# Hybrid decoder trunk on eight cores: squares added in pairs before the sum over partitions, pool projection ahead of keys and queries, copies of one bank kept on one engine

### Which function is being tuned?

```python
def rms_norm(x, g):
    xf = x.astype(jnp.float32)
    y = xf * lax.rsqrt(jnp.mean(xf * xf, axis=-1, keepdims=True) + RMS_EPS)
    return (y * g.astype(jnp.float32)).astype(x.dtype)

def swiglu(x, wg, wu, wd):
    return (jax.nn.silu(x @ wg) * (x @ wu)) @ wd

def trunk_layer(x, ...):
    h = x + 0.5 * rms_norm(swiglu(rms_norm(x, norm_g[0]), f1g, f1u, f1d), norm_g[1])
    u = rms_norm(h, norm_g[2])
    z = u @ w_in                     # split into q, k, v, ga, gb, pu
    ...
    attn = window_attention(q, k_ext, v_ext, sinks, pos0)      # 8 heads, 2 key heads, window 128
    g_ext = jnp.concatenate([conv_buf, ga * jax.nn.sigmoid(gb)], axis=1)
    conv = conv_module(g_ext, dw_w, dw_b, ln_g, ln_b, pw_w)    # depthwise, 31 taps, layer norm, 256 x 256
    p_ext = jnp.concatenate([pool_buf, pu], axis=1)
    pool = pool_mixer(p_ext, pos0, pool_w, pool_scale)         # trailing means over 2, 4, 8, 16
    mix = jnp.concatenate([attn, conv, pool], axis=-1) @ w_out
    h = h + rms_norm(mix, norm_g[3])
    y = h + 0.5 * rms_norm(swiglu(rms_norm(h, norm_g[4]), f2g, f2u, f2d), norm_g[5])
    return (y, k_ext[:, -WINDOW:], v_ext[:, -WINDOW:], g_ext[:, -(CONV_K - 1):], p_ext[:, -(POOL_MAX - 1):])
```

### Which lines change?

`pair` adds a row piece of squares to its neighbour on VectorE, in place and in bf16, four times for each norm; `stats` then reads pieces 0, 2, 4 and 6 only, 4 matmuls for each block in place of 8. In the projection the pool panel (panel 5) is computed first, no longer last. The key copies to `stg` move from ScalarE to VectorE, and the query copies to `qzS` from VectorE to ScalarE, so that each of these banks is read by one engine. In `norm_fin` the multiplications come behind one more `yield`. The scheduler's model now counts the wait for another reader of a PSUM bank, takes VectorE work as ready 1 us ahead of its queue in place of 1.5, and takes what is ready within 0.3 us for ready now, before 0.03; the layer norm task stands before attention in its list.

```diff
--- before.py
+++ after.py
@@ -35,6 +35,7 @@
 class Reg:
     def __init__(self, name, pending=None):
         self.name = name
+        self.psum = False
         self.lw = None
         self.rd = dict(pending) if pending else {}
         self.wt = 0.0
@@ -92,7 +93,7 @@
 
         for r in rd:
             add(r.lw)
-            if getattr(r, "psum", False):
+            if r.psum:
                 for s_, v_ in r.rd.items():
                     if s_ is not E.sem:
                         add((s_, v_))
@@ -261,6 +262,8 @@
         st = t
         for r in rd:
             st = max(st, r.wt)
+            if r.psum:
+                st = max(st, r.rt - 0.06)
         for w in wr:
             st = max(st, w.wt if en != "pe" else 0.0, w.rt)
         end = st + dur
@@ -311,6 +314,9 @@
         self.pe = 0.0
         self.main0 = None
 
+AHEAD = {"act": 1.5, "dve": 1}
+NOW = 0.3
+
 class Sched:
     def __init__(self, M, bank_time):
         self.M = M
@@ -330,7 +336,7 @@
         for r in regs:
             t = max(t, (r().wt if callable(r) else r.wt) + 0.25)
         for e in engs:
-            t = max(t, self.M.eng[e] - 1.5)
+            t = max(t, self.M.eng[e] - AHEAD[e])
         return t
 
     def run(self):
@@ -348,7 +354,7 @@
                     if k.grp is not None and k.grp.main0 is None:
                         k.grp.main0 = self.main_pe
                 t = self.ready(k.need)
-                key = (0, 0.0, self.rank(k), n) if t <= now + 0.03 else (1, t, self.rank(k), n)
+                key = (0, 0.0, self.rank(k), n) if t <= now + NOW else (1, t, self.rank(k), n)
                 if bkey is None or key < bkey:
                     best, bkey = k, key
             k = best
@@ -595,7 +601,7 @@
                 wst["issued"] = j + 1
                 wpos[j] = slot
                 if plan is None or j >= len(plan):
-                    M.dma("pool", [], [r_w[slot]], 0.55, 3.75)
+                    M.dma("pool", [], [r_w[slot]], 0.6, 3.75)
                     return
                 key, src, n = plan[j]
                 dma("pool", wslot[slot][:, 0:n], src, [], [r_w[slot]], d_w[slot], size=3.75)
@@ -618,13 +624,16 @@
             def wdone(s):
                 w_issue(s)
 
+            def pair(src, regs, d):
+                tt(src[:, d, :], src[:, d, :], src[:, d + 1, :], ALU.add, regs[d:d + 2], [regs[d]])
+
             def stats(src, regs, half):
                 out = []
                 for (b0, bn) in BLK:
                     pb, pr, pi = pa()
-                    for k in range(KC):
-                        mm(pb[:, 0:bn], onesm[:, :], src[:, k, b0:b0 + bn], k == 0, k == KC - 1,
-                           [regs[k], r_const], [pr], k == KC - 1)
+                    for k in range(0, KC, 2):
+                        mm(pb[:, 0:bn], onesm[:, :], src[:, k, b0:b0 + bn], k == 0, k == KC - 2,
+                           [regs[k], r_const], [pr], k == KC - 2)
                     out.append((pb, pr, pi, b0, bn))
                 rs, rr = rot("rstd", rstd, r_rstd)
                 for (pb, pr, pi, b0, bn) in out:
@@ -642,7 +651,11 @@
                         if d:
                             yield (r_x[s][d:d + 2], 0, ("act",))
                         act(xn[:, d:d + 2, :], xs[s][:, d:d + 2, :], AF.Square, r_x[s][d:d + 2], squares[d:d + 2])
-                yield (squares, 2, ())
+                        if d:
+                            pair(xn, squares, d - 2)
+                yield (squares[KC - 2:], 0, ("dve",))
+                pair(sqsrc, squares, KC - 2)
+                yield (squares[0:KC:2], 2, ())
                 rs, rr = stats(sqsrc, squares, False)
                 yield ([rr], 0, ("dve",))
                 regs = getregs()
@@ -654,7 +667,9 @@
                         yield ([], 0, ("dve",))
 
             def g_post(s, l, i, ob, r_ob, sq, r_sq, half, hook):
-                yield (r_sq, 2, ())
+                yield (r_sq[KC - 2:], 0, ("dve",))
+                pair(sq, r_sq, KC - 2)
+                yield (r_sq[0:KC:2], 2, ())
                 rs, rr = stats(sq, r_sq, half)
                 yield ([rr], 0, ("dve",))
                 for d0 in range(0, KC, 2):
@@ -697,6 +712,8 @@
             def g_down(l, wh):
                 for d in range(KC):
                     yield ([wpeek] + (r_h if d == 0 else []), 1, ())
+                    if d and d % 2 == 0:
+                        pair(sqF, r_sqF, d - 2)
                     w, rw, ws = wnext(wdn_d[l, wh, d], WSLOT, ("dn", l, wh, d))
                     for (b0, bn) in BLK:
                         if b0:
@@ -807,6 +824,28 @@
                     build()
 
                 def t_proj():
+                    yield ([wpeek] + C["xn"], 2, ())
+                    w5, rw5, ws5 = wnext(win_d[l, 5], 2048, ("in", l, 5))
+                    cpy(pu_g[:, :, 0:16], puh[:, l, :, :], [r_puh], [C["pu"]])
+                    for pc in range(2):
+                        if pc:
+                            yield ([], 2, ())
+                        for b in range(2):
+                            pb, pr, ip = proj(w5, rw5, pc * P, b)
+                            if b == 0:
+                                cpy(pu_g[:, pc, 16:288], pb[:, 0:272], [pr], [C["pu"]], nowaw=True)
+                            else:
+                                cpy(pu_g[:, pc, 288:528], pb[:, 0:240], [pr], [C["pu"]], nowaw=True)
+                                cpy(pus[:, pc, :, 16:24], pb[:, 240:272].rearrange("p (s t) -> p s t", s=4), [pr], [C[f"pus{pc}"]])
+                            pf(ip)
+                        if pc == 1:
+                            wdone(ws5)
+                    for pc in range(2):
+                        dma("sp", psn_d[l, g, :, pc], pus[:, pc, :, 16:24], [C[f"pus{pc}"]], [], d_pus)
+                    if lastp:
+                        dma("sp", pp_d[l], pu_g[:, :, 513:528], [C["pu"]], [], d_pp)
+                    else:
+                        cpy(puh[:, l, :, :], pu_g[:, :, 512:528], [C["pu"]], [r_puh])
                     for b in range(2):
                         yield ([] if b else [wpeek] + C["xn"], 1, ())
                         if b == 0:
@@ -816,10 +855,10 @@
                         for hi in range(2):
                             cpy(kz[hi * 64:(hi + 1) * 64, hi, b0:b0 + bn], pk[hi * 64:(hi + 1) * 64, 0:bn], [prk], [r_kz], nowaw=True)
                         if b == 1:
-                            act(stg[:, 0:32], pk[:, 240:272], AF.Copy, [prk], [r_stg[0]])
+                            cpy(stg[:, 0:32], pk[:, 240:272], [prk], [r_stg[0]])
                             dma("sp", ksn_d[l, g], stg[:, 0:32], [r_stg[0]], [], d_stg[0])
                             if lastp:
-                                act(stg[:, 128:256], pk[:, 112:240], AF.Copy, [prk], [r_stg[1]])
+                                cpy(stg[:, 128:256], pk[:, 112:240], [prk], [r_stg[1]])
                                 dma("sp", kp_d[l], stg[:, 128:256], [r_stg[1]], [], d_stg[1])
                         pf(ik)
                     for pi_ in range(2):
@@ -835,8 +874,8 @@
                                 else:
                                     act(qT[:, c, 272:512], pb[:, 0:240], AF.Copy, [pr], [r_qT], nowaw=True, scale=0.125)
                                     for hi in range(2):
-                                        ts(qzS[hi * 64:(hi + 1) * 64, hi * 4 + c, :], pb[hi * 64:(hi + 1) * 64, 240:272], 0.125, None,
-                                           ALU.mult, None, [pr], [r_qz], nowaw=True)
+                                        act(qzS[hi * 64:(hi + 1) * 64, hi * 4 + c, :], pb[hi * 64:(hi + 1) * 64, 240:272], AF.Copy,
+                                            [pr], [r_qz], nowaw=True, scale=0.125)
                                 pf(ip)
                         wdone(ws2)
                     for t in range(5):
@@ -857,28 +896,6 @@
                         pf(iv)
                         if t == 4:
                             wdone(ws)
-                    yield ([wpeek], 2, ())
...
                     A_xnM.recarve()
                     for n_ in ("cbf", "csq", "cs", "dbf0", "dbf1"):
                         C[n_] = A_xnM.reg(n_)
@@ -968,6 +985,7 @@
                 def norm_fin(out, n, q0):
                     act(Rt[:, 0:4 * n], Rt[:, 0:4 * n], AF.Ln, [r_Rt, r_const], [r_Rt], bias=zero1[:, 0:1])
                     act(Rt[:, 0:4 * n], Rt[:, 0:4 * n], AF.Exp, [r_Rt, r_const], [r_Rt], scale=-1.0, bias=zero1[:, 0:1])
+                    yield ([r_Rt], 0, ("dve",))
                     for hi in range(2):
                         pO, prO, iO = out[hi]
                         norm_mul(hi, pO, prO, n, q0)
@@ -982,14 +1000,14 @@
                         yield ([r_qT, r_kz], 4, ())
                         kk, PP = att_scores(j)
                         yield ([r_Rt], 0, ("act",))
-                        norm_fin(*prev)
+                        yield from norm_fin(*prev)
                         yield ([v[1] for v in PP.values()] + [r_V], 2, ())
```

(9 more changed lines are left out.)

### What did one profiled run look like?

How to read it: one execution, slowest core, us unless ns; L and a number is a source line. 1 busy time by engine, 2 the same in 40 slices (tenths; PEclk the granted TensorE clock), 3 DMA queues, 4 the chain that set the end, 5 groups by cost and what they waited for, 6 DMA issues and landing times.

```text
span 5195.2 us, 119423 instructions; the slowest of 8 cores (5183.6 to 5195.2 us)
## 1 busy us (share of the span) xinstructions
PE 5079.4 (98%) x44216; PEld 4213.7 (81%) x44216; DVE 2141.9 (41%) x4390; ACT 2497.1 (48%) x5114; POOL 670.8 (13%) x1237
## 2 busy tenths in 40 slices
PE   8999999999999999999999999999999999999998
PEld 6887887878878788788787878878888788887887
DVE  2444325453254422544225443254422644226442
ACT  3466335563355633556335563355633546336472
POOL 1111111111111111111111111111111111111110
PEclk9999999999999999999999999999999999999999
DMA  9787987878878788787997868878688776887867
GB/s 169 117 131 123 146 141 115 133 124 144 140 115 135 120 143 141 119 135 117 173 172 113 135 117 136 137 118 133 112 138 139 118 126 117 138 138 119 132 112 145
DMA packets 272081, 685.42 MB, mean 132 GB/s; under 512 B 111520, under 2 KB 119584, under 8 KB 271328
## 3 DMA queue, kind: packets, MB, share of 16 engines
q0 software_dynamic: 218512, 646.07, 77.3%
q1 hardware_dynamic: 52288, 30.52, 2.7%
q10 hardware_dynamic: 720, 1.21, 0.1%
HBM read 1312.50 MB, written 20.96 MB: 257 GB/s over the span
## 4 chain that ended last, share of the span: by engine, by line
PE 92%; DVE 3%; DMA 3%; issue 1%; ACT 1%; DVEq 0%; POOL 0%; ACTq 0%; POOLq 0%
PE pb L520 92%; DMA w<-win 1%; DVE gx L538 1%; DMA w<-wgu 1%; DVE dg L538 1%; DVE kz L535 1%; ACT Rt L529 0%; ACT L529 0%; DMA w<-wdn 0%; DMA x<-x 0%; DVE sg L544 0%; DVE gxs L535 0%; ACT sg L529 0%; DVE mixT L538 0%; ACT qT L529 0%
## 5 line engine op out<-in xcount | busy, mean ns | idle before, releaser
L520 PE MATMUL pb<-xnF,w 128*128 128x272 bf16 x22528 | 2648.6, 279 | 21.1 <-DVE mixT L538 8.6
L520 PEld LDWEIGHTS pb<-xnF,w 128*128 128x128 bf16 x22528 | 2199.7, 98 | 452.1 <-issue 33.0
L538 DVE TENSOR_TENSOR hT<-sg,pb 128x272 bf16<-128x272 f32 x1408 | 591.2, 436 | 1882.0 <-PE pb L520 1497.8
L520 PE MATMUL pb<-hT,w 128*128 128x272 bf16 x11264 | 1324.8, 279 | 1.2 <-DMA w<-wdn 0.9
L520 PEld LDWEIGHTS pb<-hT,w 128*128 128x128 bf16 x11264 | 1101.8, 98 | 204.5 <-issue 1.8
L529 ACT ACTIVATE sg<-pb 128x272 f32<-128x272 f32 x1472 | 558.4, 396 | 1234.4 <-PE pb L520 1089.6
L162 POOL DMA_DIRECT2D w<-wgu x704 | 372.2, 529 | 2946.3 <-PE pb L520 2911.7
L529 ACT ACT_TABLE_LOAD x409 | 524.7, 1283 | 141.3 <-PE pb L520 127.3
L529 ACT ACTIVATE sqF<-pb 128x272 bf16<-128x272 f32 x512 | 202.1, 395 | 685.5 <-PE pb L520 685.5
L520 PE MATMUL pb<-xnM,w 128*128 128x272 bf16 x2816 | 357.5, 290 | 62.2 <-ACT qT L529 47.2
L520 PEld LDWEIGHTS pb<-xnM,w 128*128 128x128 bf16 x2816 | 283.0, 101 | 130.2 <-issue 69.0
(11 more groups left out here) (103 smaller groups left out, 3127.6 us busy)
## 6 DMA issues: line engine op xcount, KB each, us to landing
w<-wgu POOLq DMA_DIRECT2D x704, 512.0 KB, 6.3
w<-wdn POOLq DMA_DIRECT2D x256, 704.0 KB, 9.1
w<-win POOLq DMA_DIRECT2D x96, 512.0 KB, 10.7
w<-wout POOLq DMA_DIRECT2D x64, 512.0 KB, 6.4
y<-x SPq DMA_DIRECT2D x32, 272.0 KB, 9.5
x<-x SPq DMA_DIRECT2D x28, 272.0 KB, 16.9
kso<-sk SPq DMA_DIRECT2D x4, 960.0 KB, 10.7
vso<-sv SPq DMA_DIRECT2D x4, 960.0 KB, 12.2
```

The lines of the kernel that those rows point to most:

```text
L520: op("pe", lambda e: e.matmul(out, lhsT=lhsT, rhs=rhs, start=start, stop=stop, **kw), rd, wr, mark=mark, cost=max(0.026, 0.0035 + free_siz ...
L538: op("dve", lambda e: e.tensor_tensor(out=out, in0=a, in1=b, op=o), rd, wr, nowaw=nowaw, cost=dcost(out))
```

### How fast was the old version?

| | |
|---|---|
| median of 3 runs | 5198.14 us (5195.63 to 5589.3) |
| the profiled execution | 5196.95 us, its span 5195.2 us |
| spans of the 8 cores in it | 5183.6 to 5195.2 us |
| granted TensorE clock of the 8 cores | 0.994 to 0.996 of full speed |
| PE busy | 5079.4 us (98%), 44216 matmuls |
| ScalarE (ACT) busy | 2497.1 us (48%) |
| VectorE (DVE) busy | 2141.9 us (41%), 4390 instructions |
| GpSimd (POOL) busy | 670.8 us (13%) |
| DMA queue 0 (the weights) | 646.07 MB, 77.3% of the 16 engines' span |
| chain that ended last | PE 92%, DVE 3%, DMA 3%, issue 1%, ACT 1% |

### What did the forecast say?

The prediction took TensorE, busy 5079.4 of 5195.2 us, to bound the kernel. It summed 5198 - 90 (sums) - 35 (query waits) + 5 (new waits) = 5078 us, 2.3% less, between 5052 and 5108.

### Faster or slower?

Faster: a run takes 2.6% less time than it did.

The changed kernel takes 5057 to 5060 us where the kernel before takes 5194 to 5198 us: the ratio is 0.9736, with a 95% interval of 0.9717 to 0.9755, so 2.6% or about 137 us less.

A forecast was written before the change was run, and what follows sets the result against it.

The forecast's parts named there:

- The matmuls of the sums: Sums over partitions on TensorE: halving 1536 matmuls against the constant tile removes 768, giving about 90 us back.
- its strongest other way: Additions lengthen VectorE's queue behind GLU, the 47 us wait moves to pool banks, weight waits grow 10: 5118 us; within 2%: 0.20.
- took the margin for a cost: Scheduler preferring work up to 0.3 us away: counted, together with later waits, as 5 us lost.
- The wait for the query copies: TensorE's 16 mixer waits for ScalarE's query copies, 47.2 us: one reader per bank gains 35 of 47 us.
- Part of the wait coming back at the pool banks: Pool banks, now first, are emptied by VectorE while still behind, so part of the 47 us may return there.
- The additions themselves: 384 added VectorE additions: at most 718 ns each, 276 us, mostly off the path; VectorE from 41% to about 47%.
- New waits: Later waits on TensorE, with the scheduler's preference for work up to 0.3 us away: 5 us lost.

### Why was the prediction right?

The prediction was 5078 us, 2.3% faster; the kernel takes 5057 to 5060 us, 2.6% faster (interval 2.4% to 2.8%). The main cause is twofold. Keeping each bank's copies on one engine took 16 stalls of TensorE and the low clock behind them away: that alone brings the kernel before from 5195 to 5124 us with TensorE's order unchanged. Halving the sums over partitions took 89.6 us of matmuls away, of which 80 us reach the end in the order of the changed kernel (5140.55 us without the additions, 5057 to 5060 with them). Between the two, the pool projection first and the scheduler's changes cost 16 us on top of the copies (5124 to 5141 us) as long as the additions are left out. That the time came out so near the forecast is in part luck: both the gains and the losses were forecast too small.

**The matmuls of the sums, forecast as 90 us.** Right in size: the three groups fell from 195.8 to 106.2 us. That they come off the time one for one was an assumption. In the order of the changed kernel it nearly holds, with 80 us; in the order of the kernel before it does not. With the additions alone on the kernel before, the time was 5201 to 5204 us, not 5107: the order then left the next unit's norm to the very end of `down`, TensorE waited 52.4 us in 94 places for normed pieces in place of 4.8 us in 8, and gate-up's matmuls took 31.5 us longer; in the gap looked at they ran at the lower clock. The prediction had set the condition "as long as nothing else begins to hold it up" and did not ask what could; its strongest other way looked behind GLU, while the exposed place was the switch from `down` to gate-up.

**What heals that.** The additions, the copies and the scheduler's margin at 0.3 us in place of 0.03, with nothing else of the change, give 5067 to 5070 us, within 12 us of the whole. In that kernel the mixer's output projection starts 49.8 us ahead of gate-up in the unit looked at, in place of 39.9 with the additions alone, so that the norm's sum again has matmuls behind it. Had the copies brought their 71 us and nothing else, the time would have been about 5131 us; the further 63 us come from the margin, or from the margin and the copies together. The two were not run apart, and how the scheduler comes to the other order was not followed through its single decisions. The prediction took the margin for a cost; with the additions in, it is most likely a gain.

**The wait for the query copies, forecast as 35 of 47 us.** The mechanism was right: ScalarE reads the key bank only after VectorE, which is behind with the GLU products, and the query copies stand behind that read. The size was off by a factor of two: the copies alone gave 71 us. The whole 47.2 us went, with them 18.5 us that matmuls at the lower clock had added, and some 6 us of other short waits. The other 7.6 us of the 26.1 that the group lost in the whole change came only with the rest of it: with the copies alone, four waits for projection weights had the lower clock behind them. The profile before had the sign of it: the projections' matmuls took 290 ns on average, where gate-up's, `down`'s and the output projection's, of the same shape, took 279.

By the Trainium skill ("TensorE: Matmul & The Clock Gate", Part 1: The HAM clock gate) the throttled state is the default and "activity releases the throttle". The traces agree where the clock fell: behind 11 of the 16 waits it was 0.50 to 0.63 over the next 3.5 us, and it was full again after some 3.5 us of work at one of them and 7 us at a gate-up start of the kernel with the additions alone. Behind the other five waits it never fell.

**Part of the wait coming back at the pool banks.** This was forecast as the 12 us not gained. In the whole change it did not come back. But the pool projection first, alone, is no neutral move: 5280 to 5284 us, 87 us slower, because, in the mixer looked at, its copies wait on VectorE for a transfer of old pool rows and the keys and queries stand behind them. The copies on one engine each cut this chain, since the query copies on ScalarE then wait for nothing of VectorE's. That the cut is what makes the move harmless is argued from the chain; the two together without the rest were not run.

**The additions themselves.** They were bounded at 718 ns each, 276 us, and took 439 ns each, 168.5 us; VectorE stands at 45%, below the forecast 47%. The Trainium skill ("VectorE: DVE Perf Modes", Rules for kernel authors) gives two-operand bf16 work in SBUF twice the element rate of the plain mode; the trace agrees in kind, with 439 ns for 544 bf16 elements against 718 ns for as many float ones.

**New waits, forecast as 5 us.** Too little: waits for gate-up weights grew by 12.6 us, for normed pieces by 9.1 us, all other waits together by 6.6 us, and gate-up's matmuls are busy 9.7 us longer. That is 33 us more loss than forecast. On the other side stand 58 us more gain: 12.2 us of the query wait, 26.1 us of slow matmuls in the projections, and 19.8 us of waits for projection weights and attention's products that the forecast left out. With 8.5 us that no row names, the time came out some 16 us better against the profile before than the forecast said, 18 to 21 us below its 5078.

### What carries over to other kernels?

Put a price on a stall of a few microseconds on TensorE together with the matmuls behind it, and look for it in the mean duration of the group that follows: a busy share of 98% contained 26 us here that came only from matmuls at the lower clock. Where a program makes two engines that read one PSUM bank wait for each other, the later one inherits the earlier one's backlog and hands it to everything behind it on its own queue; giving each bank one reader gave 71 us here and left the order of TensorE's work as it was. A saving on a busy engine counts only where its order still has work to cover the latency of the new chain, so judge such a change together with the schedule, and look at the places where one stage hands over to the next.

### What did the runs show of the hardware that was not expected?

Short gaps on TensorE brought its granted clock to the lower level, but not every time. In the kernel before, 11 of the 16 waits for the query copies (2.4 to 3.6 us) were followed by a clock of 0.50 to 0.63 over the next 3.5 us, and five (1.5 to 3.2 us) by 1.00; two gaps of the same 3.22 us ended in 0.55 in one place and in 1.00 in another. So the length of the gap alone does not settle it, and no run here shows what does. With the additions alone, a gap of 2.6 us followed by single matmuls 0.70 us apart had a clock of 0.50 behind it for some 7 us. In the changed kernel single gaps of 0.29 to 0.42 us at the start of gate-up left the clock of that stretch at 1.00.
